# A two-layer decoder trunk on eight cores: the first unit's key and query transposes placed later in TensorE's order, and the next layer's norm scales and biases loaded during the third row tile of the experts

## Chip, cores and metric

The kernel runs on the 8 cores of one Trainium2 chip as one program. Each core takes one sequence of the batch (2048 tokens of width 1024) through both layers; the cores exchange nothing. The metric is the device time of the slowest core, in microseconds (us); a version is judged by the median of its runs.

## The reference, cut to what matters

```python
for l in range(DEPTH):                      # 2 layers
    h = rms_norm(x, attn_norm_g[l])
    proj = h @ w_in[l]                      # pool, diff q/k/v, fox q/k/v, forget logits, gates
    y_pool = pool_mixer(u_pool, pool_w[l], pool_scale[l])
    # 4 heads of differential attention: q, k normalised per 64, scaled by a gain, rotated
    o_diff = diff_attention(q1, q2, k1, k2, dv, lam)
    # 8 heads of forgetting attention: q, k normalised and scaled, logits plus F_t - F_s
    o_fox = forgetting_attention(fq, fk, fv, logf)
    x = x + (sum over branches of gate * (branch @ w_branch)) @ w_out[l]
    hf = rms_norm(x, ffn_norm_g[l])
    x = x + hierarchical_moe(hf, ...)       # top-1 of 4 groups, top-2 of its 4 experts
    hp = rms_norm(x, ple_norm_g[l])
    x = x + sigmoid(hp @ w_ple_gate[l]) * (p[l] @ w_ple[l])
```

## The kernel before

Every engine has an instruction stream of its own, written out by hand; `sig` objects are semaphores, and each helper is named after its engine (`qk_pe` is TensorE's part, `qk_dve` VectorE's, `norm_copy` is on ScalarE, `gain_pool` on GpSimd, `gain_sp` on SyncE, whose stream holds only waits and DMA issues). Tokens stand in 16 tiles of 128.

**Attention.** The attention of a layer is 8 units: units 0 to 3 are the four differential heads (36 score steps each), units 4 to 7 pairs of forgetting heads (40 steps each). The projection of a unit (`proj_pe`, L697) is 16 tiles of 8 matmuls, 128x384 each, done in two halves of 4. VectorE copies a finished tile out of PSUM (`raw_dve`, L711 and L713). Four tiles make a group, and a unit has groups 0 to 3. For a group ScalarE squares (L722), VectorE sums (L732), ScalarE takes the root (L740, L742), VectorE multiplies (L749), GpSimd applies gains and rotation (`gain_pool`, L769 to L775), TensorE transposes (`qk_pe`, L810, 8 transposes) and VectorE copies the result into the buffer that the scores read (`qk_dve`, L815). Scores are L833 and L837, exponentials L860 and L862, the products with the values L891, and a finished block is handled by `out_dve` on VectorE. In unit 0, VectorE also prepares the lambda of the differential heads (L525 to L537).

**The order of steps.** `SPAN` runs from step -30 to the last score step of the layer. The 30 steps below 0 hold only unit 0's projection; at step n the scores of flat step n+1 stand first (`score_pe`), then the jobs of step n, then the value product of step n-1. A table of jobs sets what else stands at a step: "P" is a half of a projection tile, "K" the transposes of a group, "Y" those of an output, "F" the forget sums (L557, L558), which stand at step 2. `K_AT` puts a group's transposes 11 steps after the step in which its last projection half stands. All jobs share PSUM banks 6 and 7 in turn: `job_bank` takes the job's number in the list `JOBS` modulo 2, and `job_bank_free` makes each job wait until VectorE (or ScalarE) has emptied the bank of the job two before it. The list follows the order of the steps, so moving a "K" changes which job waits for which:

```python
def job_bank(*job):
    return 6 + job_no[job] % 2
```

Score step 0 needs the copied transposes of group 0, score step 3 those of group 1. The table serves both layers.

**Experts.** Rows are sorted by expert group into 7 row tiles (`SEG` 4, 4, 4, 4, 2, 2, 1 blocks of 128 rows). For row tile j, TensorE runs gate and up (L1530, L1540) of 4 experts, turns the rows of row tile j+1 (`sorted_pe`, L1504, and L1507, which signals `ct_mm`), then multiplies down (L1561). VectorE empties the results into three row buffers in turn (L1598), SyncE stores them (`expert_sp`, L1494), and VectorE may overwrite a buffer once its store has landed. GpSimd issues the indirect loads of expert weights: gate and up (L1431) three or four experts ahead, down (L1435) at the beginning of a row tile.

**The end of a layer.** When the last row has been stored, GpSimd gathers the rows back in token order (`gather_pool`, L1619), VectorE adds them to x (`combine_dve`, L1623), and the embedding part follows: norm (L459), transposes (L473), gate (L1645). In layer 0 the norm of layer 1 is interleaved with it. SyncE's stream at this point: the last store, the scale of the embedding norm (`gain_sp`, L435), then in layer 0 the scale of layer 1's first norm and the small parameters of layer 1 (`params_sp`, L504 to L511: 12 loads, 8 of them 64 values to each of 128 partitions), then the spill of x (`spill_sp`, L1131). The gathers run on GpSimd's DMA queue (q0 in the trace), SyncE's loads on q1.

Of the kernel before, what the change touches and what calls it, by code (L numbers as in the profile page):

```python
# [23 lines left out]
NJ = len(SEG)  # L24
# [37 lines left out]
def emit(nc, NL, layer0, table):  # L62
# [38 lines left out]
    with es:  # L101
# [5 lines left out]
        def sig(name):  # L107
            return Sig(es.enter_context(nc.semaphore(name)), name, table)
# [177 lines left out]
        hs_tp, hs_copy, ct_mm, ct_act = sig("hs_tp"), sig("hs_copy"), sig("ct_mm"), sig("ct_act")  # L286
# [60 lines left out]
        RAW_AT = {n: [(k[1], k[2]) for k in v if k[0] == "P" and k[3]] for n, v in PARTS.items()}  # L347
        GROUPS_AT = {n: [(u, t // 4) for u, t in v if t % 4 == 3] for n, v in RAW_AT.items()}
        U_AT = {n: [(k[1], k[2]) for k in v if k[0] == "U" and k[3]] for n, v in PARTS.items()}
        K_AT = {n + 11: v for n, v in GROUPS_AT.items() if v}  # L350
        W_AT = {n + 6: v for n, v in U_AT.items() if v}
        Y_AT = {START[u] + i: (u, g) for u in UNITS for i, g in (((10, 0), (17, 1), (28, 2)) if u < 4 else ((8, 0), (17, 1), (29, 2)))}
        Y_AT.update({START[u] + 7: (u - 1, 3) for u in UNITS if u})
# [6 lines left out]
        def step_jobs(n):  # L360
            jobs = [("K", u, g) for u, g in K_AT.get(n, [])]
            if n in Y_AT:
                jobs.append(("Y",) + Y_AT[n])
            if n == FORGET_STEP:
                jobs.append(("F", 0, 0))
            jobs += [("W", g, q) for g, q in W_AT.get(n, [])]
            parts = PARTS.get(n, [])
            ends = [part for part in parts[0:1] if part[3]]
            return ends + jobs + parts[len(ends):]
# [57 lines left out]

        def gain_sp(e, li, n):
            if n == 0 and li:
                e.wait_ge(*ct_mm.at(li - 1, NJ - 1))  # L430
            elif n == 1:
                e.wait_ge(*br_dve.at(li, 93, 1))
            elif n == 2:
                e.wait_ge(*ea_dve.at(li, 4 * NJ - 1, 1))
            e.dma_start(out=g_bc[n], in_=norm_g[n][li].partition_broadcast(128)).then_inc(*gain_load[n].dma(li))  # L435
# [1052 lines left out]

        def expert_sp(e, li):
            for j in range(NJ):  # L1490
                for tt in range(SEG[j]):
                    ix = BASE[j] + tt
                    e.wait_ge(*y_ev.at(li, j, tt, 1))
                    e.dma_start(out=y_s[128 * ix:128 * (ix + 1)], in_=YS[ix % 3]).then_inc(*y_store[ix % 3].dma(li, ix))  # L1494
# [338 lines left out]
        @block.sync  # L1833
        def _(e):
            for i in range(4):
                e.dma_start(out=x_sb[:, 4 * i:4 * i + 4, :], in_=xv[:, 4 * i:4 * i + 4, :]).then_inc(*x_load[i].dma())
                if i == 0:
                    gain_sp(e, 0, 0)
                    e.dma_start(out=posi, in_=pos_d).then_inc(*pos_load.dma())
            params_sp(e, 0)  # L1840
            for li in range(NL):
                attention_sp(e, li)
                route_sp(e, li)
                gain_sp(e, li, 1)
                rows_sp(e, li)
                expert_sp(e, li)
                gain_sp(e, li, 2)
                if li + 1 < NL:
                    gain_sp(e, li + 1, 0)
                    params_sp(e, li + 1)  # L1850
                    spill_sp(e, li)
            for i, (a, b) in enumerate(OUT_TILES):
                e.wait_ge(*x_ple.at(NL - 1, b - 1, 1))
                e.dma_start(out=ov[:, a:b, :], in_=x_sb[:, a:b, :]).then_inc(*x_store[i].dma())
            for i in range(len(OUT_TILES)):
                e.wait_ge(*x_store[i].at())
# [51 lines left out]
```

## Time and profile before

| | us |
|---|---|
| median of 3 runs | 2768.81 |
| the three runs | 2762.99, 2768.81, 2795.5 |
| the profiled execution, whole | 2770.31 |
| its span on the slowest core (core 6) | 2768.8 |
| spans of the other seven | 2736.3 to 2753.1 |
| TensorE matmuls busy | 2327.6 (84%) |
| VectorE, ScalarE, GpSimd busy | 1508.2, 1210.3, 924.4 |

A span runs from a core's first to its last instruction; the time of the execution is 1.5 us more than the longest span. Busy time is a sum over instructions and includes none of their waits. All times below come from core 6, if no other core is named, and are counted from the beginning of its span.

### The profile page before, as it was taken

What the parts mean: (1) busy time and instruction counts of PE and PEld (TensorE: products, weight loads), DVE (VectorE), ACT (ScalarE), POOL (GpSimd) and SP (SyncE); (2) the same over time, 40 slices, a digit from 0 to 9 for tenths busy, and PEclk for the clock granted to TensorE, in tenths of its full rate; (3) what the DMA queues carried; (4) which work ended last, traced back from release to release, by engine and by line L of the source; (5) the groups of instructions that cost most, each with busy time, mean ns of one, the idle gap of its engine ahead of it and who ended that gap; (6) DMA issues with size and microseconds to landing.
All of it is one profiled execution on the core that took longest, in us unless ns stands there. A gap on an engine that the chain in (4) does not pass through costs nothing.

```text
span 2768.8 us, 51893 instructions; the slowest of 8 cores (2736.3 to 2768.8 us)
## 1 busy us (share of the span) xinstructions
PE 2327.6 (84%) x17330; PEld 1273.4 (46%) x17507; DVE 1508.2 (54%) x2960; ACT 1210.3 (44%) x1755; POOL 924.4 (33%) x1159
## 2 busy tenths in 40 slices
PE   3788888868899949996778888798789999499978
PEld 3455555544344424454344555455443444244544
DVE  3677665555354563332876667555633547433348
ACT  5466666654112342212665666566532124222235
POOL 5344455541111123222543444555411112232231
PEclk9899999989999969999898999899899999799989
DMA  8555555534634336786643333344246342458854
GB/s 164 63 58 58 59 58 62 62 36 62 116 44 47 49 118 217 210 234 218 184 95 58 59 59 59 58 62 93 17 69 121 39 40 69 141 200 244 261 185 165
DMA packets 209215, 291.71 MB, mean 105 GB/s; under 512 B 154544, under 2 KB 163264, under 8 KB 200256
## 3 DMA queue, kind: packets, MB, share of 16 engines
q0 software_dynamic: 177888, 211.82, 42.8%
q1 hardware_dynamic: 31072, 76.56, 7.9%
q8 instruction: 151, 2.47, 0.4%
q14 instruction: 104, 0.85, 0.1%
HBM read 336.86 MB, written 97.62 MB: 157 GB/s over the span
## 4 chain that ended last, share of the span: by engine, by line
PE 64%; DVE 14%; issue 10%; DMA 6%; ACT 3%; POOL 2%; another core or an unknown queue 1%; DVEq 1%; ACTq 0%; POOLq 0%; SPq 0%
PE PSa L697 11%; PE PSa L1171 10%; PE PSa L1561 5%; PE PSa L1530 5%; PE PSa L1176 5%; PE PSa L1540 5%; PE PSa L891 4%; DMA wsl<-w_branch 3%; PE PSa L844 3%; PE PSa L833 3%; PE PSa L898 2%; PE PSa L1645 2%; PE PSa L1187 2%; DVE PR L647 2%; PE PSa L602 1%
## 5 line engine op out<-in xcount | busy, mean ns | idle before, releaser
L697 PE MATMUL PSa<-wsl,hT 128*128 128x384 bf16 x1792 | 380.0, 340 | 37.2 <-DVE x_sb L713 12.4
L1171 PE MATMUL PSa<-hT,wsl 128*128 128x512 bf16 x1504 | 367.6, 385 | 24.5 <-DMA wsl<-w_branch 20.8
L1203 ACT ACTIVATE TB<-PSa 128x512 bf16<-128x512 f32 x192 | 114.6, 597 | 458.3 <-PE PSa L1171 437.2
L867 ACT ACTIVATE x_sb<-PSa 128x1024 bf16<-128x1024 f32 x224 | 226.8, 1026 | 146.0 <-PE PSa L844 106.3
L860 ACT ACTIVATE x_sb<-PSa 128x1024 bf16<-128x1024 f32 x224 | 226.2, 1024 | 86.9 <-PE PSa L833 85.9
L711 DVE COPY TFa<-PSa 128x256 f32<-128x256 f32 x256 | 107.9, 422 | 257.6 <-PE PSa L697 257.3
L1171 PEld LDWEIGHTS PSa<-hT,wsl 128*128 128x128 bf16 x1536 | 151.1, 99 | 210.4 <-issue 34.8
L697 PEld LDWEIGHTS PSa<-wsl,hT 128*128 128x128 bf16 x1792 | 152.7, 100 | 165.3 <-issue 105.5
L1176 PE MATMUL PSa<-yT,wsl 128*128 128x512 bf16 x752 | 195.2, 379 | 0.8
L801 POOL TENSOR_TENSOR R<-x_sb 128x520 bf16<-128x520 f32 (+1 forms) x160 | 169.3, 1089 | 60.7 <-PE PSa L898 60.7
L1151 POOL DMA_DIRECT2D wsl<-w_in x48 | 42.6, 888 | 429.3 <-PE PSa L1176 410.8
L1588 DVE TENSOR_TENSOR TFa<-TFa,PSa 128x512 f32<-128x512 f32 (+2 forms) x112 | 62.1, 554 | 225.7 <-PE PSa L1540 146.4
L898 PE MATMUL PSa<-R,x_sb 128*128 128x65 bf16 x2176 | 127.1, 200 | 66.1 <-DVE x_sb L956 59.3
L891 PE MATMUL PSa<-x_sb 128*128 128x129 bf16 x2176 | 181.6, 228 | 0.8 <-issue 0.4
L1224 DVE TENSOR_TENSOR TB<-TB,PSa 128x512 bf16<-128x512 bf16 x128 | 88.1, 688 | 166.0 <-PE PSa L1176 156.8
L891 PEld LDWEIGHTS PSa<-x_sb 128*128 128x128 bf16 x2176 | 150.3, 102 | 43.0 <-issue 20.7
L898 PEld LDWEIGHTS PSa<-R,x_sb 128*128 128x128 bf16 x2176 | 111.7, 102 | 105.5 <-issue 74.0
L1561 PE MATMUL PSa<-R,yT 128*128 128x512 bf16 x650 | 145.1, 381 | 11.5 <-DVE yT L1591 5.2
L760 POOL TENSOR_TENSOR x_sb<-TFa,qkg 128x512 bf16<-128x512 f32 x64 | 86.6, 1372 | 196.8 <-DVE TFa L749 196.8
L1573 ACT COPY TFa<-PSa 128x512 f32<-128x512 f32 (+2 forms) x56 | 26.8, 479 | 277.1 <-PE PSa L1536 214.8
L1530 PE MATMUL PSa<-yT,hT 128*128 128x512 bf16 (+2 forms) x756 | 135.0, 320 | 9.5 <-ACT TFa L1576 8.5
L1540 PE MATMUL PSa<-yT,hT 128*128 128x512 bf16 (+2 forms) x768 | 136.5, 322 | 2.1 <-DVE TFa L1588 1.3
(280 smaller groups left out, 4366.2 us busy)
## 6 DMA issues: line engine op xcount, KB each, us to landing
wgu_s<-moe_w_gu POOLq DMA_DIRECT2D x16, 2048.0 KB, 18.8
wsl<-w_in POOLq DMA_DIRECT2D x90, 256.0 KB, 5.4
x_sb<-x SPq DMA_DIRECT2D x8, 2048.0 KB, 12.0
wdn_s<-moe_w_dn POOLq DMA_DIRECT2D x16, 1024.0 KB, 25.1
y_s<-PR SPq DMA_DIRECT2D x28, 512.0 KB
h_s<-yT SPq DMA_DIRECT2D x32, 256.0 KB, 2.5
x_s<-x_sb SPq DMA_DIRECT2D x4, 2048.0 KB, 7.3
x_sb<-x_s SPq DMA_DIRECT2D x4, 2048.0 KB, 10.3
```

Source lines behind the costliest of these rows:

```text
L697: ins = e.matmul(bk[:, 0:384], hT[:, k, tsl(t)], wv[:, k, 0:384], start=(k == 0), stop=(k == 7))
L801: ins = e.tensor_tensor(VP[T % 4][:, a:b], Vf[u % 2][:, a:b], decay[:, u - 4, a:b, :, T].unsqueeze(3).to_broadcast([128, b - a, 2, 65]), A ...
L860: e.activation(P, PSa[:, b0:b0 + 2, :].rearrange("p b c -> p (b c)"), AF.Exp, scale=0.125).then_inc(*e_act.up(li, u, i))
L867: e.activation(P, PSa[:, b0:b0 + 2, :].rearrange("p b c -> p (b c)"), AF.Exp, scale=0.125).then_inc(*e_act.up(li, u, i))
L891: ins = e.matmul(pb[4 + j][:, a * 129:(a + 1) * 129], P[:, at:at + 128], Vd[u % 2][:, kb, :], start=(kb == 0 and a == 0), stop=(kb == 2 * ...
L898: ins = e.matmul(pb[4 + a][:, j * 65:(j + 1) * 65], P[:, at:at + 128], VP[(2 * T + j // 2) % 4][:, m, a, :], start=(m == 0 and j == 0), st ...
L1171: ins = e.matmul(pb[bg], wv[:, k, :], hT[:, k, qsl(q)], start=(k == 0), stop=(k == 7))
L1176: ins = e.matmul(pb[bb], wv[:, 8 + k, :], yT[:, n * 4 + k, qsl(q)], start=(k == 0), stop=(k == 3))
L1203: e.activation(TB[g % 2][:, 0:512], pb[2 * (g % 2)], AF.Sigmoid).then_inc(*gate_act.up(li, g))
L1530: ins = e.matmul(pb[2 * fc][:, 0:rows], wv[:, k, fc * 128:(fc + 1) * 128], hTs[:, k, 0:rows], start=(k == 0), stop=(k == 7))
L1540: ins = e.matmul(pb[2 * fc + 1][:, 0:rows], wv[:, k, 256 + fc * 128:256 + (fc + 1) * 128], hTs[:, k, 0:rows], start=(k == 0), stop=(k == 7))
L1561: ins = e.matmul(pb[4 + ix % 3], ACT4[:, c, tt * 128:(tt + 1) * 128], WD[c // 2][:, c % 2, cg * 512:(cg + 1) * 512], start=(c == 0), stop= ...
```

## The change

It has two parts. The first replaces the rule "11 steps after" for the groups 0 and 1 of unit 0, in both layers: their transposes stand at steps -6 and 1. The second moves the loads of layer 1's first norm scale and small parameters on SyncE from behind the last row store and the embedding norm's scale to the head of row tile 2, and makes them wait for `ct_mm` of row tile 2 in place of row tile 6.

```diff
-        K_AT = {n + 11: v for n, v in GROUPS_AT.items() if v}
+        K_EARLY = {(0, 0): -6, (0, 1): 1}
+        K_AT = {}
+        for n_, v_ in GROUPS_AT.items():
+            for ug_ in v_:
+                K_AT.setdefault(K_EARLY.get(ug_, n_ + 11), []).append(ug_)
...
         def gain_sp(e, li, n):
             if n == 0 and li:
-                e.wait_ge(*ct_mm.at(li - 1, NJ - 1))
+                e.wait_ge(*ct_mm.at(li - 1, 2))
...
         def expert_sp(e, li):
             for j in range(NJ):
+                if j == 2 and li + 1 < NL:
+                    gain_sp(e, li + 1, 0)
+                    params_sp(e, li + 1)
                 for tt in range(SEG[j]):
...
                 gain_sp(e, li, 2)
                 if li + 1 < NL:
-                    gain_sp(e, li + 1, 0)
-                    params_sp(e, li + 1)
                     spill_sp(e, li)
```

The change adds four lines above these functions, so line numbers of the kernel after are 4 higher there (L814 for L810), and 7 higher from `expert_sp` on.

**First place: the transposes of group 0, unit 0.** TensorE before, from the first projection matmul of the layer to the first scores (L697 projection, L810 transposes, L833 scores):

```order
L697 MATMUL PSa<-R,hT 128x384 x64
L810 MATMUL PSa<-ident_b,x_sb 128x128 x8
L697 MATMUL PSa<-R,hT 128x384 x32
L810 MATMUL PSa<-ident_b,x_sb 128x128 x8
L697 MATMUL PSa<-R,hT 128x384 x4
L833 MATMUL PSa<-x_sb 128x256 x2
```

TensorE after, the same stretch:

```order
L701 MATMUL PSa<-R,hT 128x384 x88
L814 MATMUL PSa<-ident_b,x_sb 128x128 x8
L701 MATMUL PSa<-R,hT 128x384 x12
L837 MATMUL PSa<-x_sb 128x256 x2
L837 MATMUL PSa<-x_sb 128x128 x2
L841 MATMUL PSa<-negm,ident_b 128x128 x4
```

Group 0's transposes stand 24 matmuls (tiles 8, 9 and 10) later, and group 1's are gone from in front of the first scores. VectorE before, from the copy of tile 7 on (L711 and L713 copy a tile, L732 sums, L533 to L537 are lambda, L749 multiplies, L815 copies transposes):

```order
L711 COPY TFa<-PSa 128x256
L713 CAST x_sb<-PSa 128x128
L815 COPY x_sb<-PSa 128x2x512
L711 COPY TFa<-PSa 128x256
L713 CAST x_sb<-PSa 128x128
L732 TENSOR_REDUCE sm<-x_sb 128x16
L533 TENSOR_TENSOR lam<-lam 128x1
L535 TENSOR_SCALAR lam<-lam 128x1
L537 TENSOR_SCALAR subg<-subg 128x128
L711 COPY TFa<-PSa 128x256
L713 CAST x_sb<-PSa 128x128
L749 TENSOR_TENSOR TFa<-TFa,sm 128x1024
```

VectorE after, from the sum of group 1 on:

```order
L736 TENSOR_REDUCE sm<-x_sb 128x16
L537 TENSOR_TENSOR lam<-lam 128x1
L539 TENSOR_SCALAR lam<-lam 128x1
L541 TENSOR_SCALAR subg<-subg 128x128
L715 COPY TFa<-PSa 128x256
L717 CAST x_sb<-PSa 128x128
L753 TENSOR_TENSOR TFa<-TFa,sm 128x1024
L715 COPY TFa<-PSa 128x256
L717 CAST x_sb<-PSa 128x128
L819 COPY x_sb<-PSa 128x2x512
L715 COPY TFa<-PSa 128x256
L717 CAST x_sb<-PSa 128x128
```

The copy of group 0's transposes moved from in front of group 1's sum and multiplication to behind both, and behind the copy of tile 10.

**Second place: the transposes of group 1, TensorE.** Before they are the fourth row of the first piece. Between the third scores and the forget sums (L557, L558) there stood:

```order
L833 MATMUL PSa<-x_sb 128x256 x2
L833 MATMUL PSa<-x_sb 128x128 x2
L837 MATMUL PSa<-negm,ident_b 128x128 x4
L891 MATMUL PSa<-x_sb 128x129 x6
L833 MATMUL PSa<-x_sb 128x256 x4
L697 MATMUL PSa<-R,hT 128x384 x4
L557 MATMUL PSa<-TB,tri_f 128x128
```

After:

```order
L837 MATMUL PSa<-x_sb 128x256 x2
L837 MATMUL PSa<-x_sb 128x128 x2
L841 MATMUL PSa<-negm,ident_b 128x128 x4
L814 MATMUL PSa<-ident_b,x_sb 128x128 x8
L895 MATMUL PSa<-x_sb 128x129 x6
L837 MATMUL PSa<-x_sb 128x256 x4
L701 MATMUL PSa<-R,hT 128x384 x4
L561 MATMUL PSa<-TB,tri_f 128x128
```

The transposes now stand directly behind the scores of step 2, with one value product (6 matmuls) between them and the scores of step 3, which read them. The forget sums' number in the list is unchanged, but the job two before them is now projection tile 13 in place of tile 12.

**Third place: SyncE in layer 0.** Before, from the last two row stores (L1494) on; the first spill (L1131) follows the loads:

```order
L1494 DMA y_s<-PR 128x1024 x2
L1494 DMA y_s<-yT 128x1024
L435 DMA TFa<-ple_norm_g 128x1024
L435 DMA yT<-attn_norm_g 128x1024
L504 DMA qkg<-diff_qn_g 128x64
```

After, around the end of row tile 1 (its last stores are the first row):

```order
L1501 DMA y_s<-PR 128x1024 x2
L439 DMA yT<-attn_norm_g 128x1024
L508 DMA qkg<-diff_qn_g 128x64
L509 DMA qkg<-diff_qn_g 128x64
L510 DMA qkg<-diff_kn_g 128x64
L511 DMA qkg<-diff_kn_g 128x64
```

The 13 loads stand between the stores of row tiles 1 and 2; behind the last row store there remain the embedding norm's scale and the spill.

## Rows read from the trace of the kernel before

**Rows 1.** Cores: span and mean granted TensorE clock, slowest core.

```profile
core 6: 2768.8 us, clock 0.932
```

**Rows 2.** Timeline, TensorE, layer 0: start, us, engine, line, operation, [idle before <-releaser].

```profile
79.52 0.61 PE L810 MATMUL PSa<-ident_b,x_sb 128*128 128x128 bf16 x8 [4.17 <-POOL x_sb L775]
79.97 7.04 PE L697 MATMUL PSa<-R,hT 128*128 128x384 bf16 x32
90.60 0.86 PE L810 MATMUL PSa<-ident_b,x_sb 128*128 128x128 bf16 x8 [3.59 <-POOL x_sb L775]
...
98.66 0.81 PE L697 MATMUL PSa<-R,hT 128*128 128x384 bf16 x4 [0.43 <-DVE x_sb L713]
...
105.80 2.72 PE L697 MATMUL PSa<-R,hT 128*128 128x384 bf16 x8 [3.85 <-DVE Gc L578]
```

**Rows 3.** Windows, core 6: stretch, length, busy by engine (instructions), granted clock, DMA share, GB/s.

```profile
90.60:94.60 4.00, 4.00 (x24) 2.08 (x24) 0.69 (x1) 0.79 (x2) 0.91 (x2) 0.57 0.79 131
```

**Rows 4.** Timeline, GpSimd, layer 0: the last instruction of group 1.

```profile
90.00 0.45 POOL L775 TENSOR_TENSOR x_sb<-x_sb 128x128 bf16<-128x128 f32 x1
```

**Rows 5.** Timeline, TensorE, layer 1: the same two transposes.

```profile
1451.63 0.61 PE L810 MATMUL PSa<-ident_b,x_sb 128*128 128x128 bf16 x8 [4.17 <-POOL x_sb L775]
...
1462.71 0.82 PE L810 MATMUL PSa<-ident_b,x_sb 128*128 128x128 bf16 x8 [3.59 <-POOL x_sb L775]
```

**Rows 6.** Timeline, VectorE, layer 0.

```profile
77.23 0.41 DVE L711 COPY TFa<-PSa 128x256 f32<-128x256 f32 x1
77.57 0.28 DVE L713 CAST x_sb<-PSa 128x128 bf16<-128x128 f32 x1
...
82.80 1.21 DVE L732 TENSOR_REDUCE sm<-x_sb 128x16 f32<-128x1024 bf16 x1
...
85.05 1.22 DVE L749 TENSOR_TENSOR TFa<-TFa,sm 128x1024 f32<-128x1024 f32 x1
```

**Rows 7.** Timeline, VectorE, core 6: first combine of layer 0 and of layer 1.

```profile
1319.18 1.23 DVE L1623 TENSOR_TENSOR x_sb<-x_sb,yT 128x1024 f32<-128x1024 f32 x1 [21.72 <-DMA yT<-y_s,pos_u]
...
2672.46 1.23 DVE L1623 TENSOR_TENSOR x_sb<-x_sb,yT 128x1024 f32<-128x1024 f32 x1 [8.25 <-DMA yT<-y_s,pos_u]
```

**Rows 8.** Timeline, TensorE, core 6: the first transposes behind them.

```profile
1324.72 1.01 PE L473 MATMUL PSa<-ident_b,TB 128*128 128x128 bf16 x8 [21.13 <-DVE TB L459]
...
2678.48 1.01 PE L473 MATMUL PSa<-ident_b,TB 128*128 128x128 bf16 x8 [7.95 <-DVE TB L459]
```

**Rows 9.** Timeline, GpSimd: the first gather of layer 0 and of layer 1.

```profile
1302.06 0.94 POOL L1619 DMA_INDIRECT yT<-y_s,pos_u  x1 [16.81 <-issue]
...
2668.17 0.94 POOL L1619 DMA_INDIRECT yT<-y_s,pos_u  x1 [18.09 <-DMA y_s<-yT]
```

**Rows 10.** DMA queues, 1306 to 1312 us: kind, packets, MB, share of 16 engines.

```profile
q1 hardware_dynamic: 584, 0.13, 9.6%
```

**Rows 11.** Timeline, SyncE, layer 0: first and last small load, first store of row tile 2.

```profile
1174.38 0.32 SPq L1494 DMA_DIRECT2D y_s<-yT  x1
...
1299.19 0.45 SPq L504 DMA_DIRECT2D qkg<-diff_qn_g  x1
...
1316.59 0.65 SPq L511 DMA_DIRECT2D pools<-pool_scale  x1
```

**Rows 12.** Timeline, VectorE, core 7: first combine of layer 0 and of layer 1.

```profile
1300.84 1.23 DVE L1623 TENSOR_TENSOR x_sb<-x_sb,yT 128x1024 f32<-128x1024 f32 x1 [12.94 <-DMA yT<-y_s,pos_u]
...
2652.20 1.23 DVE L1623 TENSOR_TENSOR x_sb<-x_sb,yT 128x1024 f32<-128x1024 f32 x1 [10.56 <-DMA yT<-y_s,pos_u]
```

**Rows 13.** Windows in the experts, layer 0 (columns as in rows 3).

```profile
1150.00:1162.00 12.00, 11.95 (x54) 5.10 (x54) 4.14 (x6) 3.08 (x6) 2.88 (x3) 1.00 0.99 227
...
1180.00:1187.00 7.00, 6.95 (x32) 3.01 (x32) 2.08 (x3) 0.94 (x2) 1.89 (x2) 1.00 0.39 152
```

**Rows 14.** Timeline in row tile 2: the load of down weights, the matmuls that need them.

```profile
1137.78 0.94 POOL L1435 DMA_INDIRECT R<-wdn_s,widx  x1 [9.26 <-PE PSa L1561]
...
1170.11 13.76 PE L1561 MATMUL PSa<-R,yT 128*128 128x512 bf16 x62 [0.23 <-issue]
```

## The prediction

> **What bounds the kernel now.** I read the spans of the cores first: the slowest, core 6, takes 2768.8 us [rows 1], 15.7 us more than the next (2753.1 us), so its trace decides. The profiled execution is 2770.31 us, 1.5 us above that span and 1.5 us above the median of the runs shown, so a sum made on the trace carries over to the median to within that. The busy table and the chain of waits come next: TensorE is busy for 84% of the span, so what can be won are the stretches in which it stands still. Third, I read TensorE's timeline at the two places that the change touches.
>
> At the beginning of a layer TensorE stands still twice for GpSimd: 4.17 us before group 0's transposes and 3.59 us before group 1's [rows 2]. Layer 1 has the same two waits, to the hundredth [rows 5]. The stretch behind the second has a mean granted clock of 0.57, near the lower of the two levels (1.2 and 2.4 GHz), after 3.6 us without a matmul; its 4.0 us would be about 2.3 us at the upper level, so the wait costs another 1.7 us [rows 3].
>
> At the end of layer 0 VectorE waits 21.72 us for the first gathered rows, at the end of layer 1 only 8.25 us [rows 7]; TensorE stands still 21.13 and 7.95 us there [rows 8]. The work is the same, and what stands in front is the same, but for the 13 loads that SyncE issues behind the last store in layer 0 only. The first gather was issued at 1302.06 us and combined at 1319.18, 17.1 us later; in layer 1 it took from 2668.17 to 2672.46, 4.3 us [rows 7, 9]. The small loads are issued from 1299.19 to 1317.24 us [rows 11]. In the middle of this the queues show 584 packets and 0.13 MB on q1 in 6 us, and no data on the gathers' queue q0, though the gathers had been issued from 1302 us on [rows 9, 10]. So the last thing to end there is the small loads, not the gathers.
>
> **Part 1: the transposes of groups 0 and 1.** Nothing is added or removed, 16 transposes change place. From the end of tile 7 (79.52 - 4.17 = 75.35 us) to the projection half behind the forget sums (98.66 us) TensorE takes 23.3 us [rows 2]. Of these 4.17 + 3.59 + 0.43 are waits and 1.7 the half clock [rows 2, 3], which leaves 13.4 us of work. I work out the waits of the new order with a tile of projection at 7.04 / 4 = 1.76 us, transposes at 0.45 us [rows 2], VectorE's copy of a tile at 0.62 us, its sum and its multiplication at 1.2 us each [rows 6].
>
> - Group 0's transposes now come three tiles later, at 75.35 + 3 x 1.76 = 80.6 us at the earliest. GpSimd's data were there at 79.5 us. The 4.17 us go.
> - Late next is VectorE. It ends the copy of tile 7 only at 77.85 us [rows 6], and each job needs the bank of the job two before it. Tiles 8 and 9, which ran on behind the old wait, now wait 0.5 and 0.25 us for copies; group 0's transposes wait 0.3 us for the copy of tile 9, which stands behind group 1's sum and the lambda.
> - Tile 11 shares its bank with tile 10, whose copy now stands behind group 1's multiplication: this ends at about 82.8 us, the copy at 83.4 us, and TensorE was ready at 82.2 us: 1.2 us. The copy of group 0's transposes ends at 84.1 us, the first scores come at 86.1 us: no wait.
> - Group 1's multiplication ends at 82.8 in place of 86.3 us, since VectorE no longer stands behind the late transposes [rows 6]. GpSimd needs 4.2 us from there (86.28 to 90.45) [rows 4, 6], so it is done at 87.0 us, and TensorE reaches these transposes at about 89.0 us. The 3.59 us go, and the half clock with them.
> - The scores of step 3 are one value product behind the transposes and wait for VectorE's copy: 0.4 us. The forget sums now wait for the copy of tile 13, which stands behind group 2's sum: 0.8 us in place of the 0.43 us that the half behind them waited.
>
> Waits left: 0.5 + 0.25 + 0.3 + 1.2 + 0.4 + 0.8 = 3.5 us. 13.4 + 3.5 = 16.9 us against 23.3: 6.4 us less in a layer, and I take 6. The following wait of 3.85 us, for VectorE at the forget sums [rows 2], stays: the VectorE chain in it begins with the copy of tile 14, which TensorE sets, so it moves along. Two layers: 12 us. Bounds for a layer: all waits gone, 4.17 + 3.59 + 1.7 = 9.5 us; and, if my six small waits are each 2.5 times as long, 23.3 - 13.4 - 8.8 = 1.1 us. A loss would take small waits of over 9.9 us in sum, and nothing but VectorE copies of under 1 us and two passes of 1.2 us stands in front of them.
>
> **Part 2: the 13 loads.** At the end of layer 0 they go from in front of the gathers. Layer 1 shows the place without them: 21.13 - 7.95 = 13.2 us less on TensorE [rows 8], 13.5 us on VectorE [rows 7]; late next is the gather itself. I take 13 us. Bounds: core 7 shows only 12.94 - 10.56 = 2.4 us between its layers [rows 12]; upper 13.5 us. Core 6 sets the end, and the others are at least 15.7 us ahead.
>
> Where they go, SyncE passes them between the last store of row tile 1 (about 1138 us) and the first of row tile 2 (1174.38 us) [rows 11]: 36 us, and the loads took 18 us. Behind the new wait (`ct_mm` of row tile 2, done before those last stores) stand only these loads and row tile 2's stores; VectorE waits for a store only three buffers later. On the DMA engines they meet the weights: share 0.99 from 1150 to 1162 us, but 0.39 from 1180 on [rows 13]. The down weights are issued at 1137.78 us and used at 1170.11 [rows 14], 32 us later; with the engines held for the whole 18 us they have 14 us left. TensorE shows no wait for a DMA in this stage. I put this cost at 0, with bounds of 0 and 11 us (the stores 10 us late and one more us of weights).
>
> The Trainium skill, page "DMA: Bandwidth & Descriptors", section "Queues, rings and completion order", says that each DMA engine goes round the queues for which it has work and changes after every packet. By that the gathers would have had their turn between the small loads; rows 10 show six microseconds in which only q1 moved data, so the trace does not agree here. By the row the sum is 25 us, by the rule the second part would bring next to nothing and the sum would be 12 us (the second rival).
>
> **Sum.** 12 + 13 = 25 us: 2770.3 - 25 = 2745.3 us for the profiled execution, 2743.8 us for the median. Part of core 6's long wait for the gathers may be this one execution's luck, so I add 2 us and predict 2746 us, 0.8% less than before. That is within the 2% which a measurement of this kernel can tell from no change.
>
> **Rivals.**
>
> 1. *The order pays little.* VectorE becomes the wait: the copies of tiles 10 and 13 and of group 1's transposes stand behind longer work, and the small waits grow to 7 us in a layer. For it: three of them hang on VectorE's order, as the 3.85 us at the forget sums do [rows 2]. Against it: VectorE stands idle for much of the stretch before. 3 us a layer, 6 + 13 = 19: 2751 us.
> 2. *The loads do not hold the gathers.* The 17 us have another cause (this moment's load on the memory, from all cores), or the queues take turns. For it: core 7, with the same loads, waits only 12.94 us [rows 12]. Against: layer 1 without them, and the silent q0. Only part 1 is left: 2770.3 - 12 = 2758 us. The page named above states the rule that would give this.
> 3. *The loads starve the experts: slower.* In row tile 2 the engines are nearly full [rows 13]. If small packets and weight packets hold each other up, the loads take not 18 but over 60 us. Then the down weights land at about 1190 in place of before 1170 us [rows 14], and the stores of row tile 2 come behind the loads, so VectorE and then TensorE wait another 10 us, with about 2 us of half clock as in [rows 3]: 32 us, more than the 25 us won, 2777 us. It decides from 57 us on (32 us that the down weights have, plus the 25 us of gain). Half as far (45 us) it costs 13 us: 2759 us. For it: the silence of q0 under these loads [rows 10]. Against: 36 us of room on SyncE, 32 us on the weights, and a half-idle stretch at 1180 us [rows 13].
>
> **How the numbers follow.** Forecast 0.62, with a range of its own from 2739 to 2752 us (part 1 between 4 and 8 us a layer, part 2 between 9 and 13.5 us). Rival 1: 0.14, 2751 us. Rival 2: 0.14, 2758 us. Rival 3: 0.07, of which 0.02 is past 2770 us. Something else 0.03. The range of 8 in 10 reaches from 2737 us (waits gone but for 1.5 us a layer: 16 + 13.5 us, and a little scatter) to 2761 us (rivals 1, 2 and the mild form of 3). A change of over 2% (55 us) is in none of these cases, in either direction: faster 0.01, within 2% 0.97, slower 0.02.
>
> **What would show it.** In the profile after: no wait for GpSimd before L814; waits under 1.5 us each before tile 11, score step 3 and the forget sums; the forget sums' own wait still near 3.8 us; the third scores of a layer some 6 us earlier. At the end of layer 0 the first combine waits 8 to 9 us, as in layer 1; the small loads stand at 1130 to 1155 us, and TensorE has no DMA wait in row tiles 2 and 3. I am wrong if the first gather still takes over 10 us (rival 2), if a wait for VectorE over 2 us stands between tile 8 and the forget sums (rival 1), or if L1561 or L1598 wait in row tile 2 (rival 3).

## The result and the profile after

The changed kernel's median is 2796.83 us over 12 runs (2742.03 to 3022.21 us), that of before in the same comparison 2765.24 us. In half of the changed kernel's runs the cores of one die ran at a lower clock, as they now and then do with either kernel, and every ratio below leaves such runs out on both sides. The ratio is 0.9936, with a 95% interval from 0.9917 to 0.9956. On the 2765.24 us of before that is 2747.5 us (2742.3 to 2753.1 us), 17.7 us less.

The profiled execution's slowest core is now core 5, with core 7 0.8 us behind it; in before it was core 6, with a lead of 15.7 us [rows 1]. The cores, span and granted clock:

```profile
core 5: 2747.9 us, clock 0.922
core 6: 2739.2 us, clock 0.932
core 7: 2747.1 us, clock 0.927
```

**Part 1.** TensorE's timeline of layer 0 on core 6, the core of [rows 2] (columns as there; the code's lines stand 4 further down, L814 was L810):

```profile
75.89 1.46 PE L701 MATMUL PSa<-R,hT 128*128 128x384 bf16 x8 [0.58 <-DVE x_sb L717]
77.96 1.46 PE L701 MATMUL PSa<-R,hT 128*128 128x384 bf16 x8 [0.61 <-DVE x_sb L717]
80.29 1.46 PE L701 MATMUL PSa<-R,hT 128*128 128x384 bf16 x8 [0.87 <-DVE x_sb L717]
82.56 0.61 PE L814 MATMUL PSa<-ident_b,x_sb 128*128 128x128 bf16 x8 [0.81 <-DVE x_sb L717]
84.11 2.11 PE L701 MATMUL PSa<-R,hT 128*128 128x384 bf16 x12 [0.95 <-DVE x_sb L717]
86.16 0.34 PE L837 MATMUL PSa<-x_sb 64*128 64x256 bf16 x4
...
88.99 0.61 PE L814 MATMUL PSa<-ident_b,x_sb 128*128 128x128 bf16 x8
...
90.65 0.40 PE L837 MATMUL PSa<-x_sb 64*128 64x256 bf16 x4 [0.71 <-DVE x_sb L819]
...
92.78 0.46 PE L561 MATMUL PSa<-TB,tri_f 128*128 128x128 f32 x2 [0.98 <-DVE x_sb L717]
...
93.30 0.81 PE L701 MATMUL PSa<-R,hT 128*128 128x384 bf16 x4
...
100.45 1.50 PE L701 MATMUL PSa<-R,hT 128*128 128x384 bf16 x8 [3.85 <-DVE Gc L582]
```

No wait for GpSimd stands before either L814 any more. In their place are seven waits for VectorE, 0.58 to 0.98 us, 5.51 us in sum; the one at the forget sums is the same 3.85 us. From the end of tile 7 (75.31 us) to the projection half behind the forget sums (93.30 us) it takes 18.0 us, in before 23.3.

**Part 2.** SyncE now issues the 13 loads between the stores of row tiles 1 and 2; core 5, first and last of them and the next store (compare [rows 11]):

```profile
1143.72 0.38 SPq L439 DMA_DIRECT2D yT<-attn_norm_g  x1
...
1152.27 0.45 SPq L515 DMA_DIRECT2D pools<-pool_scale  x1
1179.79 0.33 SPq L1501 DMA_DIRECT2D y_s<-yT  x1
```

The first combine of layer 0, VectorE on core 5, no longer waits as in [rows 7]:

```profile
1310.18 1.23 DVE L1630 TENSOR_TENSOR x_sb<-x_sb,yT 128x1024 f32<-128x1024 f32 x1 [9.10 <-DMA yT<-y_s,pos_u]
```

So far it went as forecast. What was not forecast begins in row tile 2, where VectorE now waits for a row store before it may fill the buffer again. It does so on all eight cores, for 1.37 to 4.74 us; in before only core 1 does, for 1.37 us. On core 3:

```profile
1169.01 1.29 DVE L1605 COPY yT<-PSa 128x512 f32<-128x512 f32 x2 [4.74 <-DMA y_s<-yT]
```

In this execution these waits cost TensorE nothing: row tiles 2 and 3 are as long as before. The loss stands further on. On core 6, whose TensorE waited for no down weights before, three waits for them have come up, in row tiles 4, 5 and 6:

```profile
1221.06 8.54 PE L1568 MATMUL PSa<-R,yT 128*128 128x512 bf16 x31 [2.38 <-DMA R<-wdn_s,widx]
1251.16 8.98 PE L1568 MATMUL PSa<-R,yT 128*128 128x512 bf16 x31 [5.72 <-DMA R<-wdn_s,widx]
1273.99 6.05 PE L1568 MATMUL PSa<-R,yT 128*128 128x512 bf16 x15 [5.66 <-DMA R<-wdn_s,widx]
```

One core doesn't tell what a change does here, so I measured stages on all eight. "Start" is from the first projection to the projection behind the forget sums (the 105.80 us of [rows 2]), mean of the cores, layer 0; "experts" from the first gate matmul of layer 0 to the last eviction; "tiles 4 + 5" from the end of row tile 3's down matmuls to the end of row tile 5's; "gather" from the last eviction to the first combine (both counted at the start of that eviction). The stages are means of the eight cores of one profiled execution. "Cores" is the mean span of the cores over the runs that the ratio counts, less that of the kernel before in the same comparison. Where there is no interval, only one or two such runs stand behind the row.

| kernel | start | experts | tiles 4 + 5 | gather | cores | ratio, 95% interval |
|---|---|---|---|---|---|---|
| before | 43.5 | 260.5 | 49.6 | 17.6 | | |
| changed | 38.5 | 263.7 | 53.9 | 9.9 | | 0.9936, 0.9917 to 0.9956 |
| order_only | 38.7 | 260.1 | 49.7 | 17.8 | -10.2 | 0.9944, 0.9919 to 0.9969 |
| loads_only | 44.2 | 267.1 | 56.5 | 9.8 | -2.4 | 0.9987, 0.9967 to 1.0007 |
| loads_behind_gathers | 44.2 | 260.4 | 49.7 | 9.9 | -11.2 | 0.9955, 0.9931 to 0.9978 |
| both_again | 38.1 | 267.1 | 54.5 | 9.9 | -17.1 | 0.9928, 0.9897 to 0.9959 |
| both_third | 38.0 | 268.5 | 56.9 | 9.6 | -12.3 | 0.9958, 0.9933 to 0.9983 |
| pool_loads_late | 44.2 | 261.9 | 51.3 | 9.7 | -6.3 | |
| gain_alone | 43.9 | 260.6 | 50.0 | 9.4 | -10.9 | |
| small_loads_twice | 43.9 | 293.3 | 50.1 | 9.5 | +23.4 | 1.0079, 1.0059 to 1.0098 |
| order_loads_behind | 38.1 | 259.8 | 49.6 | 9.6 | -21.1 | 0.9922, 0.9897 to 0.9948 |
| order_loads_behind_again | 38.0 | 261.2 | 50.1 | 9.8 | -19.6 | |
| second_group_alone | 41.3 | 261.1 | 49.7 | 9.8 | | |
| forget_early | | 259.1 | 49.6 | 9.5 | -21.1 | 0.9922, 0.9896 to 0.9948 |

The changed kernel wins 5.0 us at the start of layer 0, 5.7 us at that of layer 1, and 7.7 us at the gathers, and gives back 3.2 us in the experts of layer 0 in this execution, 6.6 and 8.0 us in the two repetitions. Row tiles 1 to 3 take 46.8, 46.8 and 45.2 us in both kernels: the loss is all in tiles 4 and 5.

In the repetitions tile 3 grew too, on one or two cores each, and there the waits of VectorE in row tile 2 were longer: 18.34 us on core 4 of both_again, 11.14 on its core 1, 12.49 on core 1 of both_third. On the first of these TensorE stands still 8.34 us for it, and tile 3 takes 54.9 us. VectorE there:

```profile
1172.99 1.29 DVE L1605 COPY yT<-PSa 128x512 f32<-128x512 f32 x2 [18.34 <-DMA y_s<-yT]
```

### The profile page after: what moved, and what is told of

Read it like the earlier page. It is cut to its first block, busy times and chain, and to the rows that moved or that the text cites. A ratio compares the mean times of both kernels' runs of the same rounds, so it can differ in the third digit from the quotient of the medians.

```text
span 2747.9 us, 52070 instructions; the slowest of 8 cores (2731.6 to 2747.9 us)
## 1 busy us (share of the span) xinstructions
PE 2366.9 (86%) x17507; PEld 1283.7 (47%) x17507; DVE 1507.0 (55%) x2960; ACT 1212.7 (44%) x1755; POOL 925.2 (34%) x1159
## 4 chain that ended last, share of the span: by engine, by line
PE 67%; DVE 13%; issue 9%; DMA 6%; ACT 2%; POOL 2%; DVEq 1%; ACTq 0%; POOLq 0%; SPq 0%
PE PSa L701 12%; PE PSa L1175 11%; PE PSa L1568 5%; PE PSa L1180 5%; PE PSa L1547 5%; PE PSa L1537 5%; PE PSa L895 4%; PE PSa L837 3%; DMA wsl<-w_branch 3%; PE PSa L848 3%; PE PSa L1652 2%; PE PSa L902 2%; PE PSa L1191 2%; DVE PR L651 2%; PE PSa L606 1%
## 5 line engine op out<-in xcount | busy, mean ns | idle before, releaser
L701 PE MATMUL PSa<-wsl,hT 128*128 128x384 bf16 x1792 | 396.8, 352 | 35.6 <-DVE x_sb L717 11.2
L1175 PE MATMUL PSa<-hT,wsl 128*128 128x512 bf16 x1536 | 367.2, 382 | 19.3 <-DMA wsl<-w_branch 17.1
L895 PE MATMUL PSa<-x_sb 128*128 128x129 bf16 x2176 | 193.0, 237 | 2.5 <-issue 2.5
L895 PEld LDWEIGHTS PSa<-x_sb 128*128 128x128 bf16 x2176 | 160.5, 107 | 50.2 <-issue 23.2
L1568 PE MATMUL PSa<-R,yT 128*128 128x512 bf16 x672 | 150.0, 384 | 13.4 <-DMA R<-wdn_s,widx 8.3
```

What stands on the lines that cost most here:

```text
L701: ins = e.matmul(bk[:, 0:384], hT[:, k, tsl(t)], wv[:, k, 0:384], start=(k == 0), stop=(k == 7))
L895: ins = e.matmul(pb[4 + j][:, a * 129:(a + 1) * 129], P[:, at:at + 128], Vd[u % 2][:, kb, :], start=(kb == 0 and a == 0), stop=(kb == 2 * ...
L1175: ins = e.matmul(pb[bg], wv[:, k, :], hT[:, k, qsl(q)], start=(k == 0), stop=(k == 7))
L1568: ins = e.matmul(pb[4 + ix % 3], ACT4[:, c, tt * 128:(tt + 1) * 128], WD[c // 2][:, c % 2, cg * 512:(cg + 1) * 512], start=(c == 0), stop= ...
```

## The experiments

**The two parts apart.** order_only has the first hunk of the diff alone, loads_only the other three.

> Part 1 alone on the kernel before: transposes of groups 0 and 1 at steps -6 and 1, the 13 loads at the end of the layer as before. Theory (each part pays for itself, part 1 some 6 us a layer): the waits for GpSimd before L810 at the layers' beginnings (4.2 and 3.6 us) are gone on every core, the first score stands 5 to 8 us earlier, the time is 12 us less than before (ratio about 0.9955), and the first gathers still wait 13 to 20 us on most cores in layer 0. Rival (part 1's gain is given back in attention, because VectorE is the bound there): the first score is earlier, the end of unit 7 is not; ratio 0.999 to 1.001.

> Part 2 alone: the 13 loads at the head of row tile 2, the order of the transposes as before. Theory A (the moved loads are free in the experts): first gathers wait 8 to 10 us on all cores, layer 0's expert stage keeps its 257 to 263 us, ratio about 0.9965 (8 to 10 us). Theory B (the loads set the weights back, and the gain is partly given back): the first gathers wait as short, but layer 0's expert stage is 3 to 8 us longer than its 260 us, with waits for down weights at L1568 in row tiles 3 to 6 on all cores; ratio 0.998 to 1.0.

order_only: 0.9944, the cores on average 10.2 us shorter. loads_only: 0.9987, which is no difference that can be told. What can be told of the gain is part 1's. In loads_only the gathers' wait fell from 17.6 to 9.8 us, and the experts grew by 6.6 us: Theory B, with waits for down weights on seven of the eight cores. Core 2 has no wait for down weights in tiles 4 and 5 of before. In loads_only its TensorE shows one of 6.67 us in tile 4:

```profile
1245.23 9.48 PE L1564 MATMUL PSa<-R,yT 128*128 128x512 bf16 x31 [6.67 <-DMA R<-wdn_s,widx]
```

and GpSimd's, with the load of these weights and the two small loads of its own that it issues in this row tile:

```profile
1219.11 0.95 POOL L1435 DMA_INDIRECT R<-wdn_s,widx  x1 [12.38 <-PE PSa L1564]
...
1226.71 0.84 POOL L517 DMA_DIRECT2D poolw<-pool_w  x1
1227.52 0.96 POOL L518 DMA_DIRECT2D wfz<-w_in  x1
```

**The loads behind the gathers.** The kernel before, with the loads where they were, but waiting until the first and the fourth combined tile are there:

```diff
                 if li + 1 < NL:
+                    e.wait_ge(*x_moe.at(li, 0))
                     gain_sp(e, li + 1, 0)
+                    e.wait_ge(*x_moe.at(li, 3))
                     params_sp(e, li + 1)
```

> The kernel before, but at the end of layer 0 SyncE waits for the first combine before the norm scale and for the fourth before the 12 small loads; experts are untouched. Theory (the small loads hold the gathers): the first combine waits 8 to 10 us in layer 0 as in layer 1, and the expert stage is that of before; if the expert stage gave something back in loads_only, this one is faster than it by that much, ratio about 0.996 unless the later gathers are now held. Rival (the long wait in layer 0 has another cause than the loads): the first combine still waits 13 us or more.

> The changed kernel once more, on the same chip as the three others. Theory: its ratio (0.9936 before) is the sum of the two single ones; if each part is 0.9955 and 0.9965 the sum is 0.992. Rival (the parts overlap or hinder each other): it is no better than the better of the two.

loads_behind_gathers: 0.9955; gathers 9.9 us, experts 260.4 us. So the small loads did hold the gathers, and to put them behind the gathers gives the same 7.7 us at no cost. Between it and loads_only, both timed in the same comparison, only the loads' place differs, and it is the experts that differ, by 6.7 us. both_again came to 0.9928, where order_only and loads_only multiply to 0.9931: as far as the intervals tell, the two parts of the change add up.

The windows show what the small loads leave behind. Both are core 2, in row tile 3, 85 to 95 us behind the last eviction of row tile 1 in either kernel (columns as in [rows 3]). With the loads behind the gathers:

```profile
1206.00:1211.00 5.00, 4.95 (x24) 2.25 (x23) 2.08 (x3) 0.00 (x0) 0.00 (x0) 1.00 0.61 233
1211.00:1216.00 5.00, 5.00 (x37) 3.30 (x35) 1.87 (x4) 0.66 (x2) 1.77 (x2) 1.00 0.50 202
```

and with them in row tile 2 (loads_only):

```profile
1211.00:1216.00 5.00, 4.95 (x24) 2.23 (x23) 2.07 (x3) 0.00 (x0) 0.00 (x0) 1.00 1.04 303
1216.00:1221.00 5.00, 5.00 (x35) 3.22 (x34) 1.80 (x3) 0.66 (x2) 1.59 (x2) 1.00 1.02 339
```

DMA share 0.61 and 0.50 against 1.04 and 1.02 (the packets' times are summed, so the share can pass 1): I read it so that the engines are still behind when row tile 4 begins, and tile 4 needs as many weights as tile 3 in 24.8 us in place of 45.2.

**Is it a backlog, and whose?** pool_loads_late is loads_only with GpSimd's two small loads moved from row tile 4 to row tile 6:

```diff
-                if n == 17 and li + 1 < NL:
+                if n == 25 and li + 1 < NL:
                     params_pool(e, li + 1)
```

> loads_only, but GpSimd issues its two own loads of the next layer (poolw and wfz, also of small pieces) at expert 25 (row tile 6) in place of expert 17 (row tile 4). Known from the runs before: with the 13 loads in row tile 2 the row tiles 4 and 5 of layer 0 take 29.4 + 27.1 us (mean of the cores) in place of 24.8 + 24.8, with waits of TensorE for down weights. Theory A (the 13 small loads alone leave a backlog on the DMA engines, which comes out when the short row tiles begin): tiles 4 and 5 stay at 53 us or more, layer 0's experts at 265 to 268 us, time 0.998 of before. Theory B (GpSimd's small loads, issued right ahead of the gate and up weights, meet that backlog and are needed for the damage): tiles 4 and 5 fall back to within 1.5 us of 49.6 in sum, experts 261 to 262.5 us, time about 0.996.

Tiles 4 + 5 took 51.3 us and the experts 261.9 us: nearly Theory B. Of the loss of 6.6 us 1.4 are left, most of it on two cores (core 3 waits 6.2 us for down weights in tile 4, core 1 4.0 us). With GpSimd's small loads in row tile 4 and the 13 loads elsewhere tiles 4 + 5 take 49.6 us, as in before; with the 13 loads in row tile 2 and GpSimd's elsewhere the loss is little; with both in these places it is 6.6 us. It is one profile, and the spread of the four kernels with both (3.2 to 8.0 us) says how far to trust it.

gain_alone is loads_only with the norm scale alone in row tile 2:

```diff
                     gain_sp(e, li + 1, 0)
-                    params_sp(e, li + 1)
...
                 if li + 1 < NL:
+                    e.wait_ge(*x_moe.at(li, 3))
+                    params_sp(e, li + 1)
```

> Of the 13 loads only the norm scale (512 KB, pieces of 4 KB) stands in row tile 2; the 12 parameter loads (some 2,000 pieces of 256 and 512 bytes) wait for the gathers. Theory A1 (the small pieces hold the DMA engines): experts of layer 0 at 260 to 261.5 us as in the kernel before, row tiles 4 and 5 at 24.8 each; the first gather wait about 10 us. Theory A2 (any load there costs, by its time or by its place): experts 263 us or more, with waits for down weights in row tiles 4 and 5.

Experts 260.6 us, tiles 4 + 5 at 50.0 us: Theory A1. The 512 KB in pieces of 4 KB are free in this one profile; the cost comes with the parameters, some 0.45 MB in small pieces. (The pieces run from 4 bytes to 1 KB: 64 values to each partition in 8 of the loads, and the last load, `pools`, has 512 pieces of 4 bytes.)

small_loads_twice is loads_only with a first set of the same loads (`params_again_sp`: the 12 and the norm scale, into the same places, then a wait for their landing):

```diff
                 if j == 2 and li + 1 < NL:
+                    e.wait_ge(*ct_mm.at(li, 2))
+                    params_again_sp(e, li + 1)
                     gain_sp(e, li + 1, 0)
```

> loads_only, with the 13 small loads of row tile 2 issued twice, the second set behind the landing of the first. Theory A (cost by the engines' time that the small loads take): the experts of layer 0 lose about twice as much as in loads_only, 260.5 + 2 x 6.6 = 274 us (270 to 278), mostly in row tiles 3 to 5; time about 1.001 to 1.003 of before. Theory C (it is the place and order on the queues, or the scatter of one execution, and not the amount): 264 to 268 us as with one set, time 0.998. Theory D (a late landing of these loads or the stores behind them): VectorE or TensorE waits for a store's buffer in row tile 2 or 3.

It came out far beyond all of these, 293.3 us for the experts and 1.0079, and in row tile 3 (77.5 us in place of 45.2), not in 4 and 5. SyncE on core 2: the last load of the first set, the first and the last of the second, the first store of row tile 2:

```profile
1133.88 6.32 SPq L524 DMA_DIRECT2D yT<-attn_norm_g  x1
1169.88 0.33 SPq L436 DMA_DIRECT2D yT<-attn_norm_g  x1
...
1189.38 3.92 SPq L512 DMA_DIRECT2D pools<-pool_scale  x1
1193.40 6.09 SPq L1513 DMA_DIRECT2D y_s<-yT  x1
```

VectorE, which may not overwrite that store's buffer, and TensorE behind it:

```profile
1214.42 1.29 DVE L1617 COPY yT<-PSa 128x512 f32<-128x512 f32 x2 [52.32 <-DMA y_s<-yT]
```

```profile
1216.45 3.57 PE L1559 MATMUL PSa<-yT,hT 128*128 128x512 bf16 x8 [42.33 <-DVE TFa L1607]
```

This is Theory D, and it is one half of my third rival: the loads hold the queue from 1119 to 1193 us, and the stores of row tile 2 come late. The other half, down weights that come late in row tile 2, did not happen: row tile 2 takes its 46.8 us, and TensorE waits for no down weights in it. The experts take 32.8 us longer; that the rival had 32 us is luck, as it made them up of 20 us of late weights, 10 us of stores and 2 us of half clock. With one set the same wait for the store is there too, 1.37 to 4.74 us on the cores of the changed kernel and up to 18.34 us in its repetitions. As a test of the backlog the experiment says nothing, since the first set's landing, not its amount, made the delay: it came 30 us after the last issue, under the weights' traffic. TensorE, idle from 1174 us on, is granted half its clock (0.50 from 1180 to 1190 us).

**Which of the two waits pays.** second_group_alone is order_loads_behind (below) with this edit, so group 0's transposes stand where they stood before:

```diff
-        K_EARLY = {(0, 0): -6, (0, 1): 1}
+        K_EARLY = {(0, 1): 1}
```

> order_loads_behind, with only group 1's transposes moved; group 0's stand where they stood in before. If the two waits are independent: from the first projection to the first scores 30.9 us as in loads_behind_gathers or a little less (group 0's 4.17 us wait stays), the second wait for GpSimd (3.59 us) and its half clock are gone, so 4.5 to 5 us of the 6.5 to 7 us... stated as one number: between first projection and the forget sums' wait, 3.5 to 5 us less than before and 2 to 3 us more than with both. Rival: with group 0 early, VectorE ends group 1's multiplication late as before (86 us), and the moved transposes still wait for GpSimd by 1 to 2 us.

TensorE on core 1, both L814:

```profile
78.96 0.93 PE L814 MATMUL PSa<-ident_b,x_sb 128*128 128x128 bf16 x8 [4.17 <-POOL x_sb L779]
...
91.71 0.61 PE L814 MATMUL PSa<-ident_b,x_sb 128*128 128x128 bf16 x8 [0.82 <-DVE x_sb L717]
```

The 4.17 us are back to the hundredth, group 1's wait for GpSimd is gone, and 0.82 us for VectorE stand in its place. The start of layer 0 takes 40.3 to 40.6 us on cores 1 to 5, against 38.1 with both and 43.5 to 44.2 in the kernels with none: group 1 gives 3 to 4 us (3.5 to 5 were expected), group 0 2.3 us more. (Cores 0, 6 and 7 were granted 0.78 to 0.81 of the clock from 60 to 110 us, the others 0.89 to 0.93. The profiled execution's 2771.26 us, with a mean granted clock of 0.914 to 0.921 on cores 4 to 7, are not a time to compare.) Moved alone, group 1's transposes do not wait for GpSimd; the rival falls.

**A better version.** order_loads_behind has the changed kernel's order, with the loads behind the gathers.

> The changed kernel's order of the transposes with the before kernel's place of the 13 loads, which now wait for the gathers (gain behind the first combined tile, parameters behind the fourth). If the two parts are independent and each keeps what it gave alone (0.9944 and 0.9955): 0.990 (0.988 to 0.992), 2.5 to 3 us less than the changed kernel's 0.993 to 0.994; experts of layer 0 at 260 us, first gather wait at 10 us. Rival: what the loads cost in the experts is regained elsewhere (in the changed kernel the next layer's norm starts sooner), then no better than the changed kernel, 0.993 to 0.9935.

> The changed kernel once more, beside order_loads_behind_again on the same chip: 0.993 to 0.994 of before; experts of layer 0 at 263 to 267 us.

> order_loads_behind once more. If its lead over the changed kernel is real (the experts of layer 0 cost 260 us in place of 265): 0.991 to 0.992 of before, 3 to 6 us below both_third. If the first measurement was luck: equal to both_third within 2 us.

order_loads_behind: 0.9922 (0.9897 to 0.9948), the lowest with forget_early, if a little above the 0.988 to 0.992 expected. The parts add up: 10.2 + 11.2 us for them alone, 21.1 us together. (Of the 11.2 us the gathers' stage shows 7.7; the other 3.5 us lie in stages that the edit doesn't touch and that scatter by as much, and are not explained.) Repeated beside the changed kernel it had only 2 runs that count, which give the cores 7.3 us less than both_third (2728.4 against 2735.7 us on average). both_third itself came out above what was expected of it, 0.9958 and 268.5 us for the experts. The intervals of the ratios overlap, so the ratios do not show the lead over the changed kernel, but the stage that differs is apart: experts 259.8 and 261.2 us, against 263.7, 267.1 and 268.5. I hold the lead for real, some 4 to 7 us, and its size for uncertain.

forget_early is that kernel with the forget sums among the projections:

```diff
-        FORGET_STEP = 2
+        FORGET_STEP = -16
```

> order_loads_behind, with the forget sums (2 matmuls of TensorE and VectorE's chain behind them) placed 18 steps earlier, among the projections, so that TensorE no longer waits 3.7 us for VectorE at the projection behind them. Theory A (the wait is a bubble that nothing else fills): 3.7 us less in each layer, and up to 1.5 us of half clock behind it; from first projection to first scores unchanged at 24 to 25 us plus at most 2 us of a new wait for the copy; sum 5 to 9 us: 0.987 to 0.988 of before. Rival B (VectorE's chain of some 3.5 us now delays the copies of the projected tiles, at 0.6 us a tile with 1.76 us between them, and the wait comes back there): nothing won, 0.990. Rival C: the chain delays group 0's sum and so the first scores: slower than order_loads_behind.

The ratio is the same, 0.9922, the cores' mean too (both 21.1 us less than before). TensorE on core 6:

```profile
76.53 2.76 PE L701 MATMUL PSa<-R,hT 128*128 128x384 bf16 x16 [1.27 <-DVE Gc L582]
81.51 2.76 PE L701 MATMUL PSa<-R,hT 128*128 128x384 bf16 x16 [2.22 <-DVE x_sb L717]
```

VectorE there: the copies of the projection stand behind the sums' chain.

```profile
76.30 3.28 DVE L586 TENSOR_TENSOR TB<-TB 128x128 f32<-128x128 f32 x4
...
80.75 0.41 DVE L715 COPY TFa<-PSa 128x256 f32<-128x256 f32 x1
```

The wait at the forget sums, 3.85 us on this core, is gone and has come back as 1.27 + 2.22 us in front of the projections: rival B. On the mean of the cores the first scores come 3.6 us later, and at the 161st projection matmul of the layer both kernels are level (60.8 and 61.0 us behind the first). The chain is VectorE's work, and TensorE pays for it in either place.

## Why the prediction was right, and where it was not

The time (2746 us, where 0.9936 makes 2747.5 of the new median of before, and 2751.1 of the 2768.81 us that the prediction started from) lies in the range, and in the likeliest case's own. But it is the sum of a term that held and of one that did not, and that it is met to 1.5 us is luck: 22.8 us of gain were forecast and 17.7 measured, and the 3.6 us by which the starting median stood too high hid most of the difference. (The rivals' times were counted from 2770.3 us, the forecast from 1.5 us less, which decides nothing.)

1. *Part 1, 6 us a layer.* Held. The start of layer 0 is 5.0 us shorter in the changed kernel's profile and 5.4 and 5.5 us in its repetitions, that of layer 1 by 5.7 to 6.0 us, and order_only's 0.9944 makes 15.5 us (8.6 to 22.4) for two layers, where 12 were forecast (its cores are 10.2 us shorter on average). On core 6 16.9 us were worked out for the stretch from tile 7's end, and it takes 18.0. The small waits were set 2.0 us too low, 5.5 us in place of 3.5, and the work between them 0.9 us too high, 12.5 us in place of 13.4. Of the waits, tile 8 0.5, came 0.58; tile 9 0.25, came 0.61; tile 10 none, came 0.87; group 0's transposes 0.3, came 0.81; tile 11 1.2, came 0.95; the scores 0.4, came 0.71; the forget sums 0.8, came 0.98. VectorE is behind by one copy all along, not at single places. What was placed by this sum stands where it was put: the first scores at 86.16 us (86.1), group 1's transposes at 88.99 us (89.0), the third scores 26.7 us behind the first projection in place of 33.2 us (6 us earlier were forecast).
2. *The forget wait of 3.85 us stays.* It is 3.85 us. forget_early shows why it was right not to count on it.
3. *Part 2, the gathers, 13 us.* The mechanism held (loads_behind_gathers: nothing but the order of the loads and the gathers changed, and the wait fell), the size did not. The 13.2 us were core 6's, and on core 6 the wait did fall by 12.1 us, from 21.72 to 9.62; the mean of the cores is 17.6 to 9.9, so 7.7 us, with core 7's first combine at the other end [rows 12]. By taking the slowest core's difference I took the luck that had made it the slowest, and 2 us for that luck were too few. The 4 to 5 us more that core 6 had to give were no longer the end's once core 6 was not the slowest.
4. *Part 2, the experts, 0 us with bounds of 0 and 11.* This is the step that failed. It costs 3.2 to 8.0 us on the mean of the cores. Two of its supports gave way. "TensorE shows no wait for a DMA in this stage" was read on core 6; on cores 0 to 3 of the same execution TensorE waits for down weights in the last row tile, 2.7 us on the average of the eight. The stage had no room that all cores shared. And I asked whether the weights of row tile 2 would be late, by the 18 us that the loads had taken; they were not, and tiles 2 and 3 are as long as before in the changed kernel's profile. I did not follow the queue past the half-idle stretch at 1180 us [rows 13], which I counted as room. By the DMA shares of loads_only on core 2 the next half-idle stretch is used up too, and the bill comes in tile 4, where the tiles get short.
5. *The 18 us.* Issuing took 9.0 us on core 5 (1143.72 to 1152.72) and 8.5 to 16.4 us on all, not 18, but the last load landed 25.0 to 35.0 us after its issue. Time on the issuing queue was the wrong measure, and I took it for the landing too.
6. *Rival 1* did not happen, though the waits went more than half of the way from 3.5 to its 7 us: no wait for VectorE is over 1 us. *Rival 2* did not either: with the loads gone the gathers are short on every core. But 0.9987 for loads_only is what rival 2 had forecast for part 2, next to nothing, for another reason. *Rival 3* is true in a mild form with one set of loads, in both of its links. The stores come late in row tile 2 itself: of the three signs by which I wanted to be found wrong, a wait at L1598 (now L1605) in row tile 2 is there, on all eight cores, and costs TensorE something only on single cores of the repetitions. The weights come late two row tiles later than I had put it. small_loads_twice is the link of the stores at full size.

On the page "DMA: Bandwidth & Descriptors" of the Trainium skill, section "Queues, rings and completion order": the prediction set rows 10 against its rule that an engine goes round its queues packet by packet. In the changed kernel, while the small loads and weights are both under way, the two queues move packet for packet. Core 6, from 1136 to 1138 us and from 1146 to 1150 us (the second row of each is SyncE's queue):

```profile
q0 software_dynamic: 80, 0.08, 37.0%
q1 hardware_dynamic: 80, 0.02, 4.2%
```

```profile
q0 software_dynamic: 227, 1.35, 101.3%
q1 hardware_dynamic: 227, 0.00, 4.2%
```

Here the trace agrees with the rule. Rows 10 do not speak against it either: for these 6 us q0 shows no packet at all, and q1 takes only 9.6% of the engines' time, so the engines were not full of small loads. What kept the gathers' packets back until after 1312 us, 10 us behind the first issue, is open; that the place of the loads decides it, loads_behind_gathers shows with its 7.7 us. By the rule alone, as the prediction read it, part 2 would have brought nothing there.

## What to carry to other kernels

A load that is moved out of the way is not gone: follow the DMA share of the engines from its new place to the next stage whose demand is higher, on all cores, and look for the loss there, not beside the load. Here the small loads were best off behind the gathers, which cost two waits and no time that shows. Take a gain from the mean over the cores, since the slowest one is partly the slowest by luck; and before a wait is moved away from, ask whose work it is: two waits of 4 us for GpSimd could be had for 5.5 us of VectorE's copies, with no half clock behind them, but VectorE's own chain only changed its place.

## What was not expected of the hardware

- A load of 2 KB (512 pieces of 4 bytes) behind eleven other small ones lands 25.0 to 35.0 us after its issue in row tile 2 of the changed kernel, where a large store or weight load takes 4 to 8 us in the same stage of before. The DMA issues of core 2 in the changed kernel, 1110 to 1200 us (KB each; last the median time to landing in us):

```profile
pools<-pool_scale SPq DMA_DIRECT2D x1, 2.0 KB, 31.5
```

  and of the kernel before, same core and stretch:

```profile
y_s<-PR SPq DMA_DIRECT2D x5, 512.0 KB, 4.0
...
hT<-wgu_s,widx POOLq DMA_INDIRECT x8, 7.5
```

- The small loads delay large ones on the other queue. The packet counts above show how: in these stretches the weights' queue moves one packet for each small piece, at times 80 in 2 us, 0.08 MB. The same load of 1 MB on core 6, issued between 1130 and 1160 us, lands after 13.5 us in before and after 31.3 us in the changed kernel:

```profile
wsl<-w_ple_gate POOLq DMA_DIRECT2D x1, 1024.0 KB, 13.5
```

```profile
wsl<-w_ple_gate POOLq DMA_DIRECT2D x1, 1024.0 KB, 31.3
```

- Bytes do not tell the cost: 512 KB in 4 KB pieces in row tile 2 cost 0.1 us (gain_alone), some 0.45 MB in small pieces 6.5 us more (loads_only).
- Whether the same parameters in fewer and larger pieces would cost less was not tried.
- Why the two sets of small loads, SyncE's and GpSimd's, 90 us apart, need each other for the loss is argued from the backlog, not shown.
